# Factor rows without diagonals, squares off GpSimd, four up units per k-tile, four split slots, a late ring of seven

**Trace summary.** The page is one execution under the profiler, slowest core; times in us unless marked ns, Lnnn a source line. Parts: engine busy times, 40 slices in busy tenths (PEclk is TensorE's granted clock), DMA queues, the critical chain, the costliest instruction groups (busy, mean ns, idle before and its releaser), DMA issues.

```text
span 1008.8 us, 13553 instructions; the slowest of 8 cores (1003.4 to 1008.8 us)
## 1 busy us (share of the span) xinstructions
PE 976.0 (97%) x5486; PEld 934.4 (93%) x5486; DVE 586.8 (58%) x825; ACT 481.5 (48%) x683; POOL 60.8 (6%) x48
## 2 busy tenths in 40 slices
PE   7899999999999999999998999999999989999997
PEld 7899999999999999999997999999999987777776
DVE  5665454555536555464458655553333377977887
ACT  6745442444524445243344544442222246777775
POOL 0310000000000000000013000000000032112100
PEclk9899999999999999999989999999999989998999
DMA  8333433244232342226421344344333386059995
GB/s 271 129 102 105 130 100 105 64 126 125 84 105 66 127 136 89 86 74 198 126 84 42 125 134 129 131 129 126 125 125 126 105 258 203 28 168 289 314 323 200
DMA packets 37934, 139.00 MB, mean 138 GB/s; under 512 B 4720, under 2 KB 4848, under 8 KB 37360
## 3 DMA queue, kind: packets, MB, share of 16 engines
q1 hardware_dynamic: 37584, 137.59, 43.1%
q10 hardware_dynamic: 288, 0.54, 0.2%
HBM read 137.59 MB, written 0.52 MB: 137 GB/s over the span
## 4 chain that ended last, share of the span: by engine, by line
PE 82%; DVE 10%; DMA 3%; ACT 3%; issue 1%; SPq 1%; DVEq 0%; ACTq 0%
PE bank L580 27%; PE bank L582 26%; PE bank L581 26%; DVE w_cut_lo L1172 3%; DMA w_raw<-in_w_units 2%; DVE hT_lo L1173 1%; DVE x_res L1330 1%; DMA w_late<-in_w_units 1%; ACT w_cut_hi L914 1%; PE bank L650 1%; DVE y L1325 1%; PE bank L597 1%; ACT s_t L1075 1%; PE bank L666 1%; DVE s_t L1398 0%
## 5 line engine op out<-in xcount | busy, mean ns | idle before, releaser
L1172 DVE TENSOR_TENSOR w_cut_lo<-w_raw,w_cut_hi 128x1024 fp32r<-128x1024 f32 x164 | 201.8, 1232 | 187.7 <-ACT w_cut_hi L914 187.2
L914 ACT ACTIVATE w_cut_hi<-w_raw 128x1024 fp32r<-128x1024 f32 x164 | 172.3, 1052 | 122.1 <-PE bank L582 112.2
L1172 DVE TENSOR_TENSOR w_cut_lo<-w_late,w_cut_hi 128x1024 fp32r<-128x1024 f32 x78 | 98.3, 1272 | 24.2 <-ACT w_cut_hi L914 24.0
L580 PE MATMUL bank<-hT_hi,w_cut_hi 128*128 128x384 f32 x272 | 93.5, 344 | 6.5 <-DVE hT_lo L1173 6.5
L914 ACT ACTIVATE w_cut_hi<-w_late 128x1024 fp32r<-128x1024 f32 x80 | 84.6, 1063 | 27.6 <-PE bank L582 26.6
L580 PE MATMUL bank<-h_win_hi,w_cut_hi 128*128 128x384 f32 x256 | 89.2, 349 | 5.1 <-DVE kT_lo L1172 3.9
L581 PE MATMUL bank<-hT_lo,w_cut_hi 128*128 128x384 f32 x272 | 92.2, 339 | 0.0
L582 PE MATMUL bank<-hT_hi,w_cut_lo 128*128 128x384 f32 x272 | 92.2, 339 | 0.0
L582 PE MATMUL bank<-h_win_hi,w_cut_lo 128*128 128x384 f32 x256 | 87.4, 341 | 0.0
L581 PE MATMUL bank<-h_win_lo,w_cut_hi 128*128 128x384 f32 x256 | 87.4, 341 | 0.0
L580 PE MATMUL bank<-aT_hi,w_cut_hi 128*128 128x384 f32 x256 | 86.3, 337 | 0.1
(11 more groups left out here) (208 smaller groups left out, 2129.7 us busy)
## 6 DMA issues: line engine op xcount, KB each, us to landing
w_raw<-in_w_units SPq DMA_DIRECT2D x132, 512.0 KB, 3.7
w_late<-in_w_units SPq DMA_DIRECT2D x80, 512.0 KB, 6.9
w_raw<-in_x_units SPq DMA_DIRECT2D x32, 512.0 KB, 3.5
x_rest_in<-in_x_rest SPq DMA_DIRECT2D x2, 1280.0 KB, 13.8
y<-in_x_win SPq DMA_DIRECT2D x4, 384.0 KB, 7.4
dist<-in_dist SPq DMA_DIRECT2D x1, 1536.0 KB, 20.1
x_res<-in_x_win SPq DMA_DIRECT2D x1, 1536.0 KB, 10.2
q_scale<-in_q_scale SPq DMA_DIRECT2D x1, 512.0 KB, 12.1
```

Of the source, the lines that this page charges most:

```text
L580: pe.matmul(dst, stat[0], mov[0], start=first, stop=False)
L914: act.activation(w_cut[0][:, u % WS, :], raw(u), ACT.Copy).then_inc(unit_hi, 1)
L1172: return dve.tensor_tensor(dst, src, hi.bitcast(f32), ALU.subtract)
```

**Timings so far.**

| | before |
|---|---|
| time, median of 3 runs | 1011.07 us (1010.53 to 1011.24) |
| span of the profiled execution, slowest core | 1008.8 us (cores 1003.4 to 1008.8) |
| TensorE busy | 976.0 us, 97% |
| VectorE, ScalarE, GpSimd busy | 586.8, 481.5, 60.8 us |
| chain that ended last, by engine | PE 82%, DVE 10%, DMA 3%, ACT 3% |
| HBM read | 137.59 MB |

**Reference program.**

```python
for layer in range(DEPTH):
    h = rms_norm(x, g_pre_mix[layer])
    if layer % N_MIXERS == 0:
        h = retention_mixer(h, w_in_ret[r], w_out_ret[r], log_decay_fwd[r], log_decay_bwd[r])   # 4 heads, dk 256, dv 512
    else:
        h = windowed_gqa_mixer(h, w_in_attn[a], w_out_attn[a], sink_logits[a])   # 16 query, 4 key heads of 64, |t-s| <= 128
    x = x + rms_norm(h, g_post_mix[layer])
    h = squared_relu_mlp(rms_norm(x, g_pre_mlp[layer]), w_up[layer], w_down[layer])   # 1024 -> 4096 -> 1024
    x = x + rms_norm(h, g_post_mlp[layer])
# rms_norm: y = x * rsqrt(mean(x*x) + EPS) * g;  retention: o *= rsqrt(mean(o*o) + EPS); out = (silu(g) * o) @ w_out
```

**Change tried.**

1. A factor row comes from three matmuls whose stationary operand is a column of the factors broadcast to 128x128 and whose moving operand is the identity; VectorE builds no diagonal tiles.
2. GpSimd no longer adds squares. For N1 and N2 ScalarE writes the squares into `y`, and VectorE adds them in three wide additions behind the k-tiles.
3. `project_together` takes four UP units (was three) for six k-tiles (was five), the fourth one tile late, and starts on the high part of the first tile; AK takes all of AV beside it. A unit is split on VectorE between k-tiles (`INSIDE`).
4. Four split slots (was three); from the first AQ unit on a ring of nine raw (five new, the four early ones) and of seven split slots. The places where units are split change, GpSimd splits seven AO units instead of two AQ units, and the GpSimd's DMA scratch is cut to 1024 bytes.
5. Head 3: gates 2 and 3 run behind V, half of gate 2 ahead of the sums of squares, gate 3 behind the factor row, and the first two O jobs run interleaved by dt.
6. Fewer warming matmuls.

```diff
-RAW, WS = 4, 3
-LATE = 9
-
-
-WARM_START, WARM_SUM, WARM_COL, WARM_ROW = 14, 6, 3, 8
-WARM_HEAD, WARM_MIX, WARM_TURN, WARM_TOKENS = 4, 6, 6, 12
+RAW, WS = 4, 4
+LATE_RAW, LATE_WS = 5, 3
+SCRATCH = 1024
+
+
+WARM_START, WARM_SUM, WARM_COL, WARM_ROW = 14, 2, 2, 8
+WARM_TURN, WARM_TOKENS = 6, 12
...
-        gate(h, 3 if first else 2)
+        if more:
+            gate(h, 3 if first else 2)
...
         elif more:
             job(("Q", h + 1, 1), ("Q", h + 1, 1))
         else:
+            gate(h, 2)
+        job(("R", "row", h))
+        if not more:
             gate(h, 3)
-        job(("R", "row", h))
         if more:
...
-    for f in range(3):
+    for f in range(5):
         job(("UP", f), ("UP", f))
     job(("N1", "col"))
-    job(("UP", 3), ("UP", 3))
+    job(("UP", 5), ("UP", 5))
     job(("N1", "row"))
-    for f in range(4, FB):
+    for f in range(6, FB):
         job(("UP", f), ("UP", f))
     for k in range(KT):
         job(("DOWN", k), *[("DOWN", k, q) for q in range(4)])
     norm("N2post")
     for u in range(2):
         job(("AK", u), ("AK", u))
-    units.append(("AV", 0))
-    job(("N2", "col"))
     for b in range(3):
         job(("AV", b), ("AV", 0), ("AV", 1))
-    job(("N2", "row"))
 
     def attn_queries(half):
         job(("AQ", half), *[("AQ", half, i) for i in range(4)])
+
+    job(("N2", "col"))
+    attn_queries(0)
+    job(("N2", "row"))
+    attn_queries(1)
...
-TOGETHER = [[("UP", 0), ("UP", 1), ("UP", 2)], [("AK", 0), ("AK", 1)]]
-
-CUT_AT = {("Q", 0, 1): (None, False),
-          ("G", 0, 0): (None, False),
+TOGETHER = [[("UP", f) for f in range(WS)], [("AK", 0), ("AK", 1)]]
+FIRST_LATE = U["AQ", 0, 0]
+assert FIRST_LATE == U["AK", 0] + WS == U["AK", 0] + RAW
+
+
+def early_unit(slot):
+
+    return next(u for u in range(FIRST_LATE - WS, FIRST_LATE) if u % WS == slot)
...
+def raw_before(u):
+
+    d = u - FIRST_LATE
+    if d < 0:
+        return u - RAW if u >= RAW else None
+    if d >= LATE_RAW + RAW:
+        return u - LATE_RAW - RAW
+    return early_unit(d - LATE_RAW) if d >= LATE_RAW else None
...
+def cut_before(u):
+
+    d = u - FIRST_LATE
+    if d < 0:
+        return u - WS if u >= WS else None
+    if d >= LATE_WS + WS:
+        return u - LATE_WS - WS
+    return early_unit(d - LATE_WS) if d >= LATE_WS else None
...
+INSIDE = [("UP", 3), ("UP", 4), ("AV", 1), ("AQ", 0, 0)]
...
+          ("V", 0, 3): (("V", 0, 1), False),
+          ("UP", 3): (("O", RH - 1, 7), True), ("UP", 4): (("N1post", "row"), True),
+          ("UP", 5): (("N1", "col"), False), ("UP", 6): (("N1", "col"), True), ("UP", 7): (("N1", "row"), True),
+          ("UP", 8): (("UP", 2), True), ("UP", 9): (("UP", 4), True),
+          ("AV", 1): (("DOWN", KT - 1), True),
+          ("AQ", 0, 0): (("N2post", "row"), True), ("AQ", 0, 1): (("N2post", "row"), True),
+          ("AQ", 0, 2): (("N2post", "row"), True), ("AQ", 0, 3): (("N2", "col"), False),
+          ("AQ", 1, 0): (("N2", "col"), True), ("AQ", 1, 1): (("N2", "row"), True), ("AQ", 1, 2): (("AK", 1), True),
+          ("AQ", 1, 3): (("AV", 0), True),
+          **{("AO", b): (("AQ", b // 2), True) for b in range(4)},
+          **{("AO", b): (("QT", 1), True) for b in range(4, 7)},
+          **{("UP1", 0, c): (("AO", 1), True) for c in range(4, 7)}}
...
-    w_late = sb("w_late", [P, LATE, UNIT], f32)
+    w_late = sb("w_late", [P, LATE_RAW, UNIT], f32)
+    w_cut_late = pair("w_cut_late", [P, LATE_WS, UNIT])
...
-    sq_groups = {**{("V", h): (4, 3) for h in range(RH)}, ("y1",): (KT, KT - 2), ("x1",): (KT, KT - 1),
-                 ("y2",): (KT, KT - 2), ("x2",): (KT, KT - 1)}
-    GPSIMD_UNITS = [U["AQ", 0, 1], U["AQ", 1, 1]]
-    POOL_PAIRS = KT - 4
+    sq_groups = {**{("V", h): (4, 3 if h + 1 < RH else 2) for h in range(RH)}, ("y1",): (KT, KT - 2), ("y2",): (KT, KT - 2)}
+    GPSIMD_UNITS = [U["AO", b] for b in range(7)]
...
-            for g in ("y1", "x1", "x2"):
-                for i in range(1, (POOL_PAIRS if g == "y1" else sq_groups[g,][1]) + 1):
-                    pool.wait_ge(sq_ready, SQUARES[g,] + i + 1)
-                    if i > 1:
-                        pool.wait_ge(sq_used, ADDS[g,] + i - 1)
-                    first = sq[:, 0, :] if i == 1 else acc[:, :]
-                    pool.tensor_tensor(acc[:, :], first, sq[:, i % 2, :], ALU.add).then_inc(sq_used, 1)
             for u in GPSIMD_UNITS:
                 pool.wait_ge(unit_hi, u + 1)
-                pool.tensor_tensor(w_cut[1][:, u % WS, :], raw(u), w_cut[0][:, u % WS, :].bitcast(f32), ALU.subtract) \
-                    .then_inc(unit_cut_too, 1)
+                hi, lo = unit(u, slice(None))
+                pool.tensor_tensor(lo, raw(u), hi.bitcast(f32), ALU.subtract).then_inc(unit_cut_too, 1)
...
+                def first_block():
+                    hi, lo = cut(hT, 0)
+                    own = [n for n in ns if n != late]
+                    pe.wait_ge(hi_done, rounded[f"N{e}post", 0])
+                    for n in own:
+                        u, = READS[n]
+                        unit_ready(u)
+                        w_hi, w_lo = unit(u, part(0))
+                        pe.matmul(bank(n)[:, 0:WIN], w_hi, hi, start=True, stop=False)
+                        pe.matmul(bank(n)[:, 0:WIN], w_lo, hi, start=False, stop=False)
+                    pe.wait_ge(h_ready, KT * (e - 1) + 1)
+                    for n in own:
+                        u, = READS[n]
+                        pe.matmul(bank(n)[:, 0:WIN], unit(u, part(0))[0], lo, start=False, stop=False)
+
                 for k in range(until):
-                    pe.wait_ge(h_ready, ready + k + 1)
+                    if k == 0:
+                        first_block()
+                    else:
+                        pe.wait_ge(h_ready, KT * (e - 1) + k + 1)
                     for n in ns:
-                        block(n, k)
+                        if k and (n != late or k > 1):
+                            block(n, k)
                     if beside:
                         beside(k)
+                    if k == 1 and late is not None:
+                        block(late, 0)
+                        block(late, 1)
...
-            def row_factors(n, norm):
-
-                keep_warm(n, WARM_COL if norm in ("N1post", "N2post") else 0)
-                pe.wait_ge(diag_ready, NORMS[norm] + 1)
-                pe.matmul(bank(n)[:, 0:WIN], ones[:, :], diag[:, :, :].rearrange("p b t -> p (b t)"), start=True,
-                          stop=True).then_inc(job_done, 1)
...
+            def row_factors(n, norm, col, warm=0):
+
+                start(n)
+                if warm:
+                    keep_warm(n, warm)
+                pe.wait_ge(factor_ready, NORMS[norm] + 1)
+                for b in range(3):
+                    mm = pe.matmul(bank(n)[:, part(b)], col[:, b:b + 1].to_broadcast([P, P]), ident[:, :], start=True, stop=True)
+                mm.then_inc(job_done, 1)
...
+            def gate(n, h, dt):
+                if (h, dt) != (RH - 1, 2):
+                    return window(n)
+                gate_part(n, range(KT // 2, KT)).then_inc(job_done, 1)
+
+            def gate_part(n, some):
+
+                u, = READS[n]
+                for k in some:
+                    mm = mm3(bank(n)[:, 0:WIN], unit(u, part(k)), h_piece(0, k), k == 0, k == KT - 1)
+                return mm
+
             def head_norm(n, form, h):
                 if form == "row":
-                    return row_factors(n, ("R", h))
-                keep_warm(n, WARM_HEAD if h == RH - 1 else 0)
+                    return row_factors(n, ("R", h), factor)
+                if h == RH - 1:
+                    m = JOB["G", h, 2]
+                    start(m)
+                    unit_ready(READS[m][0])
+                    gate_part(m, range(KT // 2))
                 square_sums(n, ("V", h))
...
+            def first_outputs(n, h):
+
+                u = READS[n][0]
+                start(n)
+                start(n + 1)
+                unit_ready(u)
+                for dt in range(3):
+                    pe.wait_ge(mix_ready, 4 * h + dt + 1)
+                    for k in range(2):
+                        mm3(bank(n + k)[:, 0:WIN], unit(u, part(2 * dt + k)), cut(mix, dt), dt == 0, False)
+                pe.wait_ge(mix_ready, 4 * h + 4)
+                for k in range(2):
+                    mm3(bank(n + k)[:, 0:WIN], unit(u, part(6 + k)), cut(mix, 3), False, True).then_inc(job_done, 1)
+
+            def post_norm(n, form, e):
                 if form == "row":
-                    return row_factors(n, name)
-                if name in ("N1post", "N2post"):
-                    keep_warm(n, WARM_SUM)
-                square_sums(n, (g,))
+                    return row_factors(n, f"N{e}post", factor, WARM_COL)
+                square_sums(n, (f"y{e}",), WARM_SUM)
+
+            def pre_norm(n, form, e):
+                if form == "row":
```

(143 more changed lines are left out.)

103 lines of the change are left out of this document (54 added, 49 removed), and 6 rows, old and new, of the table CUT_AT.

**Outcome.** Run time went up by 1.5%.

| | before | after |
|---|---|---|
| time, median of 6 runs | 1010.8 us | 1023.94 us |
| ratio, after to before | | 1.0153 (95% interval 1.0108 to 1.0198) |
| slowest span of the profiled execution | 1008.8 us | 1034.2 us (core 5) |
| span of core 2 | 1008.8 us | 1022.2 us |
| median span of the 8 cores | 1007.4 us | 1020.5 us |

By the two medians the change makes the kernel 13.1 us, 1.3%, slower. The profiled execution took 1036.02 us, 12 us longer than the other four that the ratio of 1.0153 counts, and its cores 4 and 5 show a mean granted clock of 0.955 and 0.950 where the others have 0.975 to 0.982; so I read core 2 in what follows, and medians over the eight cores.

The account below looks back on a forecast made before the run. TensorE was taken to bound most of the kernel, with the change acting only where it starves. Savings of 6 + 4 + 2 + 4.5, about 16.5 us off 1011, gave 994.5 us; expected 995 us, between 986 and 1004.

Parts of the forecast that it names:

- Head 3: In the last head, the gates fill the wait for the factors and the mixed values: 2 us saved.
- N1post: Behind the last O job, silent GpSimd lets TensorE set the pace from the second tile, first block 2 us earlier: 6 us saved.
- N2post: Same chain as at the first post-norm, but VectorE is full from 840 us on: 4 us saved.
- Second MLP: Four more split slots take in about four more units during the attention's pause, returning 4 to 5 us from 900 to 930 us.
- The strongest way to a slower time: Seven AO splits on GpSimd stretch VectorE's softmax operations, reordered splits starve TensorE: all gain lost, near 1014 us; slower 0.07.
- the two rows read as starvation: Behind the attention's weight-queue pause, 37 and 39 matmuls run in ten microseconds where the steady state has 45.

**Why the prediction was wrong.**

The prediction was 995 us (986 to 1004), faster at 0.90. The kernel took 1023.94 us, 13.1 us more than before, where 16.5 us less had been added up. By stretches between the same instructions the forecast missed 10.5 us at N1post with UP, 9.5 us in head 3 and 7.9 us in the attention up to the second MLP, which the sum had at nothing.

**The main cause.** The change takes work out of the places where it hid the evictions of VectorE and ScalarE, and puts splits of weights in front of evictions that TensorE waits for. With four of these places put right (gate 2 of head 3 back behind the scores, four additions of squares back on GpSimd, the AO splits off GpSimd and three of them behind the softmax) the kernel took 1009.9 us, a ratio of 0.9991 (0.9981 to 1.0001) to the kernel before: 14.0 us back. The gate is the one that alone moved the time clearly, by 4.6 us.

**Head 3, forecast 2 us faster, 7.5 us slower.** The step was that two of the last head's four gate projections fill the wait behind V for the factors and the mixed values. I looked at where the gates went, to the wait for the factors and the mixed values, and not at the places they left. Behind the scores gate 2 had given VectorE 4 us to evict the last four. Without it TensorE waited 5.5 us, the granted clock behind that was 0.50 and 0.64, a second wait inside O did the same (0.61), and the stretch from the scores to the end of O went from 81.6 to 89.1 us. 1.5 us of it is a table load of ScalarE that moved with the gate, ahead of a split that the evictions queue behind. With gate 2 alone put back, and with it the table load, the stretch was 81.2 us. This is the first step that failed: the sum priced what the gates fill in their new place and put what they had covered in the old one at nothing. What is left of the change to head 3 is worth 0.4 us, not 2.

**N1post, forecast 6 us faster, 4.5 us slower with UP.** The step was that GpSimd's additions of squares stretch VectorE's work on each k-tile, and that without them TensorE sets the pace. The reading of GpSimd's cost was right: no operation that forms x (`x_res`) of this stretch on core 2 is longer than 0.62 us any more, against 1.36 us, and in N1post TensorE has enough to do from the second tile on. What was missed, the second step that failed, is the eight O jobs ahead. There VectorE now adds all squares itself, so each eviction waits for an addition, that for ScalarE's square, and that for the last eviction; the sums of squares start 4.2 us late. With the first four additions alone back on GpSimd, the distance from O to the first h block was 8.4 us instead of 12.5. Second, TensorE runs into the eighth PSUM bank: five UP jobs, N1's `col`, a sixth UP job and N1's `row` now fill all eight, and the next UP job waits 3.3 us for the bank of the first, whose eviction needs the row and stands behind a unit's split:

```profile
575.93 1.23 DVE L1287 TENSOR_TENSOR w_cut_lo<-w_raw,w_cut_hi 128x1024 fp32r<-128x1024 f32 x1 [4.02 <-ACT w_cut_hi L1028]
577.07 1.01 DVE L1489 SCALAR_TENSOR_TENSOR tmp<-bank,row 128x384 f32<-128x384 f32 x2
...
577.68 0.66 PE L619 MATMUL bank<-hT_hi,w_cut_hi 128*128 128x384 f32 x1 [3.32 <-DVE tmp L1489]
```

Behind it the granted clock is 0.50 for 3.4 us. Before, the row came after four UP jobs and two more could follow. That is read from the order of the jobs and the wait in the trace; no run tried it.

**N2post, forecast 4 us faster, 2.8 us faster with AK, AV and AQ.** The start came 3.3 us earlier (8.6 to 5.3 us). 0.5 us was given back in the products, and on core 2 a wait of 3.3 us for the key tiles (`tmp`) stands in them. It has the form of the one in UP: the waiting AQ job is the eighth behind the first AK job, whose eviction needs N2's row. No run tried this either.

**Second MLP, forecast 4 to 5 us faster, 4.8 us faster.** From 930 us on TensorE runs 45 matmuls per 10 us. Moving three of the early UP1 splits behind the turning of x took this back (96.1 to 100.2 us). The size was right, and that the gain comes from units split early is shown; no run took the added split slots away by themselves. One of the two rows read as starvation was partly something else: from 920 to 930 us the granted clock was 0.81, and 0.81 of the 45 matmuls of the steady state is 36, so the 39 counted there are no fewer than that clock allows. The four cores that did not show this clock there took about as long (99.4 to 100.5 us, against 100.3 to 100.8). The gain costs 2.3 us just ahead of it, where the rest of h1T queues behind the same splits.

**The strongest way to a slower time** had been named: GpSimd's splits in the softmax stretching VectorE, up to 1014 us, at 7%. The time went beyond it. The contention itself was weaker than said and took another form. VectorE's scores, which read PSUM, took 0.61 us beside GpSimd; what stood still was a copy of 128x4 elements, 1.84 to 1.88 us on seven cores and 6.91 us on one. Taking the splits off GpSimd gave 1.4 us of the 5.6 us that the attention had lost; the place of three of them, ahead of the first score, was the other 4.1 us (2.3 us of it because two of them took 4.66 us beside a GpSimd multiplication, where two alone take 2.35). This is the third step that failed: the sum held no term for where the splits stand.

**The chances.** 0.90 for faster came from adding up four gains, each read from a stretch where TensorE was idle, while no stretch that ran full was asked what kept it full.

What stays open: the 1.1 us ahead of the first head's X, where two unit splits stand together ahead of a score's eviction and not one, and the 3.3 us waits in UP and AK. None was tried.

**What to carry to other kernels.**

Before a job is moved, ask what it covered where it stood: on engines that work in order, a stretch without a gap can be full because of that one job, and its loss shows twice, as a wait and as the lower clock behind it (here 5.5 us, and 1.6 us in the products behind it). A split or an addition that is taken from one engine and given to another must be followed to the next operation behind it in that engine's order; a busy share of 58% for VectorE says nothing of that. Undo such a change place by place and compare stretches between instructions that both kernels have; the time of a slowest core hid two of the three effects when each was undone alone (1.1 and 0.8 us), and the stretches showed them at once.

**What the runs showed of the hardware.**

- A short VectorE copy from SBUF to SBUF (128x4, 0.16 us) waits for GpSimd. On seven cores it took 1.84 to 1.88 us, to the end of the GpSimd operation then running, though the next one followed without a gap; on one core it was passed over twice more, and took 6.91 us. In the two other kernels that left the same splits on GpSimd it took 1.84 to 2.32 us on fifteen cores and 6.92 us on one. Operations of VectorE that read one operand from PSUM took their usual 0.61 us in the same microseconds. The Trainium skill ("GPSIMD Engine Reference", section "Specifications") says that GpSimd and VectorE contend when VectorE's instruction runs in a 2-port mode or reads two SBUF inputs, and ("VectorE: DVE Perf Modes", section "What auto-detection actually checks") that an instruction whose single source and destination are in SBUF can take such a mode if their outermost sizes are even or equal. The trace agrees for these: the copy and the subtractions with two SBUF inputs were held up, the operations on PSUM were not.
- GpSimd is held up as well: with the AO splits on VectorE, ahead of the first score, the multiplication of 128x1024 that takes 2.35 us in the changed kernel took 3.26 us beside VectorE's two splits, which took 4.66 us together where two alone take 2.35.
- After 5.5 us in which TensorE did nothing, the granted clock read 0.50 in the window from 448 to 452 us and 0.64 in the next, and 1.00 again from 456 us on.
